# The difference of two softmaxes, issued ahead of the next maxima, with one operation less

### Which function is being tuned?

```python
s = jnp.einsum('bqhcd,bkhcd->bhcqk', qi, kp).astype(jnp.float32)   # c = 2 maps per head
...
p = jax.nn.softmax(jnp.where(mask, s, NEG_INF), axis=-1)
pd = p[:, :, 0] - lam * p[:, :, 1]
return jnp.einsum('bhqk,bkhe->bqhe', pd.astype(vp.dtype), vp)
```

### What was edited?

In `difference`, the product of the second reciprocal with lambda, an operation of its own, becomes a second scalar of the scaling that follows it. In the loop over units, `difference(u - 1)` is called before `maxima(u)` instead of after the `yield` that follows.

```diff
                     step(dve.reciprocal(stat[0:n, b, 2:4], stat[0:n, b, 2:4]))
-                    step(dve.tensor_scalar(stat[0:n, b, 3:4], stat[0:n, b, 3:4], small[0:n, 6 + l:7 + l], None, ALU.mult))
-                    step(dve.tensor_scalar(scaled[0:n, 0:m], prob[0:n, b, 1, 0:m], stat[0:n, b, 3:4], None, ALU.mult))
+                    step(dve.tensor_scalar(scaled[0:n, 0:m], prob[0:n, b, 1, 0:m], stat[0:n, b, 3:4],
+                                           small[0:n, 6 + l:7 + l], ALU.mult, ALU.mult))
...
                 for u in range(14):
                     if u >= 2:
                         turned(u - 2)
+                    if 1 <= u < 13:
+                        difference(u - 1)
                     if u < 12:
                         maxima(u)
                     if u >= 5 and u % 3 == 2:
                         normalised(u // 3 - 1)
                     yield
-                    if 1 <= u < 13:
-                        difference(u - 1)
                     if u == 13:
                         normalised(3)
                     yield
```

### What does the profiler show before the change?

One profiled execution on the slowest core, in us unless ns is written; L12 is line 12 of the kernel. 1 busy time (PEld: TensorE's weight loads), 2 busy tenths in 40 slices (PEclk: granted clock), 3 DMA queues, 4 the chain that ended last, 5 costly groups with the idle time before them and its releaser, 6 DMA issues.

```text
span 1625.0 us, 27553 instructions
## 1 busy us (share of the span) xinstructions
PE 1514.8 (93%) x11029; PEld 1367.5 (84%) x11029; DVE 1082.2 (67%) x1273; ACT 847.5 (52%) x913; POOL 49.5 (3%) x43
## 2 busy tenths in 40 slices
PE   5998779899998998779899999999999999999998
PEld 4987548899998987558797998979989799798996
DVE  4564442554434655441688888888878888888887
ACT  3453221444333453211477676776767767677675
POOL 1003000000000022000000000000000000000000
PEclk9998758999999998659799999999999999999999
DMA  8430001655425430001798999989999899898993
GB/s 245 143 130 1 1 1 53 221 168 181 160 75 185 143 104 1 1 1 61 258 367 290 348 358 315 365 306 348 369 305 363 297 348 390 282 359 314 348 389 115
DMA packets 273981, 353.87 MB, mean 218 GB/s; under 512 B 6936, under 2 KB 247920, under 8 KB 273792
## 3 DMA queue, kind: packets, MB, share of 16 engines
q1 hardware_dynamic: 272096, 352.65, 64.3%
q10 hardware_dynamic: 1568, 0.34, 0.1%
q0 software_dynamic: 256, 0.01, 0.0%
HBM read 351.92 MB, written 1.05 MB: 217 GB/s over the span
## 4 chain that ended last, share of the span: by engine, by line
PE 87%; DVE 8%; ACT 2%; issue 2%; DMA 1%; DVEq 0%; SPq 0%; ACTq 0%
PE ps L1717 66%; PE ps L1358 5%; PE ps L1439 3%; PE ps L1642 1%; PE ps L1665 1%; PE ps L1882 1%; PE ps L1403 1%; DVE w_lo L1153 1%; PE ps L1448 1%; PE ps L1369 1%; PE ps L1657 1%; DVE arena L1120 1%; DVE hnT L869 1%; PE ps L1895 1%; ACT wp_hi L564 1%
## 5 line engine op out<-in xcount | busy, mean ns | idle before, releaser
L1153 DVE TENSOR_TENSOR w_lo<-ring_small,w_hi 128x2048 fp32r<-128x2048 f32 x191 | 437.3, 2291 | 125.4 <-ACT w_hi L713 120.7
L713 ACT ACTIVATE w_hi<-ring_small 128x2048 fp32r<-128x2048 f32 x191 | 365.9, 1917 | 188.8 <-PE ps L1717 188.8
L1717 PE MATMUL ps<-w_hi,xm_hi 128*96 128x256 f32 x1408 | 401.6, 285 | 1.4 <-DVE hT L1341 1.3
L1717 PE MATMUL ps<-w_hi,xm_lo 128*96 128x256 f32 x1408 | 396.0, 281 | 0.0
L1717 PE MATMUL ps<-w_lo,xm_hi 128*96 128x256 f32 x1408 | 394.4, 280 | 0.0
L1153 DVE TENSOR_TENSOR w_lo<-arena,w_hi 128x2048 fp32r<-128x2048 f32 x109 | 249.8, 2292 | 50.8 <-ACT w_hi L713 46.6
L713 ACT ACTIVATE w_hi<-arena 128x2048 fp32r<-128x2048 f32 x109 | 209.6, 1923 | 99.3 <-PE ps L1717 99.3
L1717 PEld LDWEIGHTS ps<-w_hi,xm_hi 128*96 128x96 f32 x1408 | 229.3, 163 | 3.0 <-issue 3.0
L1717 PEld LDWEIGHTS ps<-w_hi,xm_lo 128*96 128x96 f32 x1408 | 229.6, 163 | 0.0
L1717 PEld LDWEIGHTS ps<-w_lo,xm_hi 128*96 128x96 f32 x1408 | 228.7, 162 | 0.0
L1717 PE MATMUL ps<-w_hi,hm_hi 128*96 128x512 f32 x352 | 139.4, 396 | 0.0
(11 more groups left out here) (264 smaller groups left out, 2292.9 us busy)
## 6 DMA issues: line engine op xcount, KB each, us to landing
ring_small<-in_moe_w_gate SPq DMA_DIRECT2D x58, 1024.0 KB, 8.2
ring_small<-in_moe_w_up SPq DMA_DIRECT2D x57, 1024.0 KB, 8.5
ring_small<-in_moe_w_down SPq DMA_DIRECT2D x48, 1024.0 KB, 7.2
arena<-in_moe_w_down SPq DMA_DIRECT2D x40, 1024.0 KB, 8.3
arena<-in_moe_w_up SPq DMA_DIRECT2D x32, 1024.0 KB, 9.6
arena<-in_moe_w_gate SPq DMA_DIRECT2D x32, 1024.0 KB, 9.3
ring_small<-in_w_in SPq DMA_DIRECT2D x24, 1024.0 KB, 5.4
ring_small<-in_ffn_w_gate SPq DMA_DIRECT2D x11, 1024.0 KB, 5.3
```

The source lines that it names most:

```text
L713: act.activation(w_hi[:, g % PARTS, :], slot(slot_no), ACT.Copy).then_inc(S.hi_ready, 1)
L1153: dve.tensor_tensor(w_lo[:, g % PARTS, :], slot(slot_no), w_hi[:, g % PARTS, :], ALU.subtract).then_inc(S.lo_ready, 1)
L1717: ins = mm(out, lhs[a], rhs[b], start=first and k == 0, stop=last and k == 2)
```

### How fast was the old version?

| | before |
|---|---|
| median of 3 runs | 1638.4 us (1630.82 to 1638.74) |
| the profiled execution, its own time | 1628.12 us |
| its span | 1625.0 us |
| PE busy | 1514.8 us (93%) |
| DVE busy | 1082.2 us (67%) |
| ACT busy | 847.5 us (52%) |
| the chain that ended last, by engine | PE 87%, DVE 8%, ACT 2%, issue 2%, DMA 1% |

### What happened to the run time?

Change in run time: -2.3%.

| | before | after |
|---|---|---|
| median | 1634.66 us (1630.82 to 1638.74, 4 runs) | 1592.88 us (1592.36 to 1595.05, 4 runs) |
| ratio | | 0.9765, 95% interval 0.973 to 0.980 |
| the profiled execution, its own time | 1628.12 us | 1592.99 us |
| its span | 1625.0 us | 1590.0 us |
| PE / DVE / ACT busy | 1514.8 / 1082.2 / 847.5 us | 1504.7 / 1076.3 / 846.4 us |

The change took 41.8 us off the median. The two profiled executions lie 35.1 us apart: that of before was shorter than any of its four timed ones, so the traces show 35 of the 42 us.

The account below looks back on a forecast made before the run. It took the in-order hand-over between engines to bound the attention passes, with no engine full. Counting 60% of TensorE's 42.9 us wait for the difference as gain, about 26 us, it forecast 1612 us, range 1598 to 1627.

Parts of the forecast that it names:

- the 1.51 us that VectorE idles before the maxima: In the attention unit shown, VectorE's idle time into which the difference's three remaining operations, issued first, were to fit.
- 60% of the wait comes back, 26 us: Attention passes: of TensorE's 42.9 us wait for the difference in 24 units, an estimated 60% comes back.
- about 26 us, both layers together: The forecast's total gain, from TensorE's shorter wait for the difference in the attention units.
- the stretch from 191 to 233 us: Attention stretch cited for no engine being full: TensorE busy 29.15 us of 42, VectorE 20.60, granted clock 0.50.
- The joined product, 6 us over 24 units, which matters only where VectorE ends last: In the difference, one small VectorE operation less, 0.25 us each; counts only where VectorE still ends last.
- The strongest way to the other side: Attention units: later maxima delay ScalarE, about 1.1 us in 24 units, some 8 us lost, 1646 us; slower: 0.03.
- The expert stage keeps its length: Expert stage, TensorE busy 824 of 840 us: same length, only starting earlier, since its loads start with it.

### Why was the prediction wrong?

In short, it forecast 1612 us (1598 to 1627) and 1592.88 us was measured: the direction and the place were right, the gain was 41.8 us and not 26. The forecast started from 1638.4 us, the median of three runs; a fourth made it 1634.66 us, which accounts for 3.7 us of the miss.

**The main cause.** The difference of a unit had been queued on VectorE behind a step of the recurrent branch, and VectorE waits in order: 2.19 us for TensorE's L1563 in the unit that was looked at. TensorE's transposes stood behind the difference in turn, 42.9 us in 24 units. With the difference ahead of that step the wait is 3.3 us. With the move alone the kernel took 1594.57 us against 1629.13 on the same chip, nearly all of the gain; with the difference behind the maxima but still ahead of the recurrent step it took 1591.72 us. The prediction named the 1.51 us that VectorE idles before the maxima as the room for the difference; that room wasn't needed.

**60% of the wait comes back, 26 us: it held.** TensorE's idle time in the two attention stretches (from a layer's first scores to the next fixed point behind its units) fell by 24.5 us, 57% of 42.9. With the move alone it fell by 21.9 us, with the difference behind the maxima by 26.1. The remainder went to other waits, as was said, most of them for steps of the recurrent branch: a copy on ScalarE (5.9 us), a masking and an addition on VectorE (4.1 and 3.0 us, from 0.5 and 0.9). The share itself was a guess: no row showed how much of the wait would come back, so that it came this close is in part luck.

**The step that failed: "about 26 us, both layers together".** The sum counted waits and held the granted clock still, although the stretch from 191 to 233 us that it quoted showed 0.50. TensorE's busy time for the same matmuls fell by another 10.4 us, from 140.8 to 130.4. Of this, 6.4 us lie behind the first transposes of each layer, where the change can act. Another 3.9 us lie ahead of them in layer 0, at a clock of 0.63 before and 1.00 after. The two clocks were apart there before the first difference was computed, so this part is chance, a difference between the two executions.

That the change itself has a part in the clock is shown by six traces. TensorE's busy time from the first transposes to the end of the stretch, both layers together, was 120.6 us in the kernel before and 124.6 and 123.1 us in two traces with the joined product alone. With the difference moved it was 114.2 us, with the move alone 114.9 us, and with the difference behind the maxima but ahead of the recurrent step 114.9 us. The 12 executions of the three kernels with the difference moved all had a mean granted clock of 0.943 to 0.948, and the 29 of the two without it whose clock is known had 0.925 to 0.942.

A single pair of rows doesn't show this. TensorE's timeline around the first transposes, before:

```profile
153.66 2.94 PE L1439 MATMUL ps<-arena 128*128 128x128 f32 x16
156.53 0.71 PE L1448 MATMUL ps<-arena 64*128 64x128 f32 x4
158.79 0.35 PE L1657 MATMUL ps<-cst,arena 128*128 128x128 f32 x1 [1.55 <-DVE arena L1120]
158.96 4.48 PE L1439 MATMUL ps<-arena 128*128 128x128 f32 x24
```

after:

```profile
152.30 2.05 PE L1439 MATMUL ps<-arena 128*128 128x128 f32 x16 [0.94 <-DVE arena L958]
154.28 0.71 PE L1448 MATMUL ps<-arena 64*128 64x128 f32 x4
154.92 0.33 PE L1657 MATMUL ps<-cst,arena 128*128 128x128 f32 x1
156.06 2.92 PE L1439 MATMUL ps<-arena 128*128 128x128 f32 x24 [0.81 <-ACT arena L608]
```

and with the joined product alone:

```profile
158.38 0.33 PE L1657 MATMUL ps<-cst,arena 128*128 128x128 f32 x1 [1.36 <-DVE arena L1120]
158.55 2.85 PE L1439 MATMUL ps<-arena 128*128 128x128 f32 x24
```

The same 24 matmuls take 4.48 us before and 2.92 us after, which is what the clock is worth. But in the third trace they take 2.85 us behind nearly the same wait: one wait doesn't decide the clock of the matmuls behind it.

The clock's part was also tested by itself. The kernel before with three useless matmuls a unit, placed where TensorE waits for the difference, took 1618.93 us against 1633.37 us. The edit lets nothing start sooner, it only fills idle time, so what was gained can only come from how fast the rest ran. With six such matmuls the mean clock of the stretches went from 0.64 to 0.79 and their length from 94.8 and 94.4 to 89.2 us each.

The clock here has two levels, 1.2 and 2.4 GHz, whose mean over a stretch is what the profile shows as 0.64 or 0.73. The Trainium skill, "TensorE: Matmul & The Clock Gate", section "What's actually happening", says that the gate sets the level by how busy the array has been recently. The runs with added matmuls agree: more busy time, 140.8 to 163.6 us in the two stretches with six, came with the higher clock. But busy time as the profile counts it isn't all: in the trace of before TensorE was busy for 13.92 of the 14.00 us from 242 us on, mostly with small matmuls (weights of 32 or 64 by 32 or 64), and its clock stayed at 0.50.

**The remaining 7 us** between 34.9 and 41.8 us stand in no trace: the profiled execution of before, 1628.12 us, was shorter than its four timed ones of 1630.82 to 1638.74 us, while the kernel after stays within 2.7 us. The clock varies here too. In 17 further executions of the kernel before, the time went from 1624.29 us at a mean clock of 0.938 to 1640.17 us at 0.925. The range's lower end, 1598 us, missed by 5 us.

**The joined product, 6 us over 24 units, which matters only where VectorE ends last.** Right in kind: without the move it took 4.2 and 4.4 us of idle time away in two traces; on top of the move 2.6 us. The scaling with two scalars takes 0.35 us for 128 columns where it took 0.28, which eats some of the removed 0.25 us. Its measured gain without the move, 15.7 and 11.8 us in two sets of runs, is larger than its own work explains. It went with the clock: the executions of 1612.3 to 1614.0 us had a mean clock of 0.939 to 0.942, those of 1621.3 to 1625.1 us 0.931 to 0.935. Why one kernel's executions fall into two such groups is open.

**The strongest way to the other side**, later maxima that delay ScalarE and end at 1646 us, did not come about: ScalarE's exponentials waited 68.6 us for the maxima after and 74.1 us before. With the maxima first the kernel took 1591.72 us, with the difference first 1592.88 us, and the intervals of their ratios to before overlap.

**The expert stage keeps its length:** 827.0 us before, 827.1 after, started 35.1 us earlier.

### What carries over to other kernels?

Where two programs are interleaved on an in-order engine, look at each operation for the wait that stands in its queue ahead of it, not only for its own: work that was ready stood behind a wait of the other program here, and taking it out was worth 35 to 42 us of 1635. When TensorE's idle time shrinks in a stretch whose granted clock is partly low, price the clock too: split the stretch between two fixed points into idle time and the busy time of the same matmuls, and expect the second to move as well. Judge a claim on the clock by several executions, since 3.9 us of it here lay ahead of the first place where TensorE needs what had changed. And judge a wait by the engine's whole idle time: 14.4 us of one wait cost nothing once other waits filled the same time.

### What did the runs show of the hardware?

Added matmuls in idle time made a kernel faster, 1618.93 against 1633.37 us with three in each of 24 units. It isn't a safe remedy: with six, four executions ranged from 1608.76 to 1716.87 us, and the longest had TensorE wait 81.6 us more in the expert stage.

TensorE ran at the half clock while it was far from idle. In the kernel with the joined product alone, a stretch of 97.3 us had it busy for 75.3 us, at a mean clock of 0.57, and the stretch of the other layer with the same work took 89.8 us at 0.67. Two identical pieces of work in one execution can so differ by 7.5 us. The full clock didn't come back with a full engine either: in the kernel before TensorE was busy for 13.92 of the 14.00 us from 242 us on and stayed at 0.50.

A second scalar per row in VectorE's scaling added a constant: for 128 columns it took 0.35 us instead of 0.28, for 256 columns 0.41 instead of 0.35. The step from 128 to 256 columns stayed at 0.06 to 0.07 us, about half a nanosecond a column, while the operation on two tensors (L1120) took 0.35 and 0.48 us, a nanosecond a column. The Trainium skill, "VectorE: DVE Perf Modes", section "Mode 2×_2P — use both read ports for one tensor", says that float32 `tensor_scalar` gets twice the rate because both read ports serve the one tensor; by these rows that holds with two scalars as well.
